# Three reorderings in a chain of transformer blocks: projection by tokens at the start of the mixers, modulation sums one projection later, stick-breaking scores between the decay levels

## The diff under test

The mixers begin with a projection by tokens (ia in the even mixer, the first half of v in the odd one). `norm_toks_pe` multiplies the first token tile with half of the weight, turns the second tile, and goes on with the other half; `second_tok_pe` does the second token tile. In the even mixer VectorE puts its half of the first tile ahead of the update of x of the second (`put_first`). In the first feed-forward and the even mixer each modulation sum comes one projection later. In the even mixer ScalarE takes the softplus of lf ahead of ga, the stick-breaking scores are computed and copied behind levels 5 and 6, log-keep is masked within level 7 (its sign is taken in a later subtraction), its sums follow the last level, and the head norms follow the exponential. LK and the output get buffers of their own or reused ones.

```diff
@@ -331,7 +331,7 @@
         f.ia, f.ga, f.vb = (sb("e" + x, [128, 2, 512], c=ph) for x in ("ia", "ga", "vb"))
         f.SC = sb("SC", [128, 2, 512], c=ph)
         f.K1, f.Q1, f.KT, f.S0 = (sb("e" + x, [128, 512], c=ph) for x in ("K1", "Q1", "KT", "S0"))
-        f.ZS, f.O = sb("ZS", [128, 4, 384], c=ph), sb("OE", [128, 2, 512], c=ph)
+        f.ZS, f.LK = (sb("e" + x, [128, 4, 384], c=ph) for x in ("ZS", "LK"))
     m.ffn = []
     for layer in range(2):
         with ExitStack() as ph:
@@ -965,6 +965,23 @@
         for t in range(2):
             norm_turn_pe(e, f, tag, t)
 
+    def norm_toks_pe(e, f, tag, name, w):
+
+        norm_turn_pe(e, f, tag, 0)
+        e.wait_ge(*at(tag, "act", 0))
+        e.wait_ge(*at(tag, "dve", 0))
+        e.wait_ge(*at("w", *name))
+        b = bank.take(e, name, 0, hold=True)
+        tok_pe(e, b, w[:, 0:4, :], 0, 512, f.HT, 0, 0, True, False)
+        norm_turn_pe(e, f, tag, 1)
+        tok_pe(e, b, w[:, 4:8, :], 0, 512, f.HT, 0, 4, False, True).then_inc(*pe(name, 0))
+        bank.drop(name, 0)
+
+    def second_tok_pe(e, f, name, w):
+        b = bank.take(e, name, 1)
+        tok_pe(e, b, w, 0, 512, f.HT, 1).then_inc(*pe(name, 1))
+        pe.leave("w", *name)
+
 
 
     def post_part_dve(e, o, row, f, hf, t):
@@ -982,7 +999,8 @@
             e.scalar_tensor_tensor(out=X[:, t, hs], in0=f.XN[:, t, hs], scalar=st[:, 2 + t:3 + t], in1=X[:, t, hs], op0=MUL,
                                    op1=ADD).then_inc(*dve(tag, "x", t, hf))
 
-    def post_norm_dve(e, o, row, f, tag, slot, between=(), last=None, parts=((0, 0), (0, 1), (1, 0))):
+    def post_norm_dve(e, o, row, f, tag, slot, between=(), last=None, parts=((0, 0), (0, 1), (1, 0)),
+                      put_first=False):
         for hf, t in parts:
             for what in between[2 * hf + t:2 * hf + t + 1]:
                 what(e)
@@ -993,8 +1011,11 @@
             post_part_dve(e, o, row, f, hf, 1)
         if last is not None:
             last(e)
+        if put_first:
+            norm_put_dve(e, f, tag, slot, 0, 0)
         post_x_dve(e, o, f, tag, 1)
-        norm_put_dve(e, f, tag, slot, 0, 0)
+        if not put_first:
+            norm_put_dve(e, f, tag, slot, 0, 0)
         scale_dve(e, f, tag, 1)
         norm_put_dve(e, f, tag, slot, 1, 1)
 
@@ -2439,7 +2460,7 @@
         e.wait_ge(*at("mx"))
         steps = iter((27, 28))
         out_pe(e, "out2", ((1024, 0),), F2.MX, lambda e: ada_sum_pe(e, next(steps)))
-        norm_pe(e, m.even, "even")
+        norm_toks_pe(e, m.even, "even", ("eia",), ring.tile(1024, 512, "eia"))
         end(pe, "pe", "second")
 
     def second_act(e):
@@ -2599,7 +2620,8 @@
             mx = F2.MX[:, 4 * hf:4 * hf + 4, :]
             own(e, dve)
             e.tensor_tensor(mx, mx, SG[hf][:, 1, :, :], ADD).then_inc(*dve("mx"))
-        post_norm_dve(e, "out2", 2, m.even, "even", 3, (lambda e: ada_step_dve(e, 28), lambda e: ada_step_dve(e, 29)))
+        post_norm_dve(e, "out2", 2, m.even, "even", 3, (lambda e: ada_step_dve(e, 28), lambda e: ada_step_dve(e, 29)),
+                      put_first=True)
         end(dve, "dve", "second")
 
 
@@ -2609,16 +2631,17 @@
     wie = T["even_w_in_3"][0]
     LEVELS = (0, 1, 2, 4, 8, 16, 32, 64)
     QL, KL = FE.XN[:, 0, :], FE.XN[:, 1, :]
-    LK = FE.XN[:, :, :].rearrange("p a d -> p (a d)")[:, 0:1536].rearrange("p (h t) -> p h t", h=4)
+    LK, OE = FE.LK, flat3(FE.qa).rearrange("p (t n) -> p t n", t=2)
 
     def flat4(x):
         return x[:, :, :].rearrange("p j t -> p (j t)")
 
     def even_sync(e):
-        for n, name in enumerate(("qa", "lf", "ia", "ga", "qb", "kb", "vb")):
+        for n, name in enumerate(("ia", "qa", "lf", "ga", "qb", "kb", "vb")):
             if n < 4:
                 ada_load(e, 30 + n)
-            ring.load(e, wie[:, 512 * n:512 * n + 512], 1024, 512, "e" + name)
+            c = 512 * ("qa", "lf", "ia", "ga", "qb", "kb", "vb").index(name)
+            ring.load(e, wie[:, c:c + 512], 1024, 512, "e" + name)
         out_sync(e, "oute", T["even_w_out_3"][0], ((1024, 0),), 34)
 
     def even_pool(e):
@@ -2638,6 +2661,7 @@
 
 
     STICK_AFTER = ((1, 2), (3, 4), (5,), (6,), (7,), (8,), (9,), ())
+    SCORES_AFTER = ((), (), (), (), (), (0, 1), (2, 3), ())
 
     def stick_piece_pe(e, s):
         name, i = (("eqb", s), ("ekb", s - 4), ("evb", s - 8))[min(s // 4, 2)]
@@ -2666,12 +2690,13 @@
 
     def even_pe(e):
         features(e, "even")
-        for n, name in enumerate(("eqa", "elf", "eia", "ega")):
-            ada_sum_pe(e, 29 + n)
-            if n < 2:
-                feats_pe(e, name, (name,), ring.tile(1024, 512, name), 4, FE.HT)
-            else:
-                toks_pe(e, name, (name,), ring.tile(1024, 512, name), FE.HT)
+        second_tok_pe(e, m.even, ("eia",), ring.tile(1024, 512, "eia"))
+        ada_sum_pe(e, 29)
+        for n, name in ((30, "eqa"), (31, "elf")):
+            feats_pe(e, name, (name,), ring.tile(1024, 512, name), 4, FE.HT)
+            ada_sum_pe(e, n)
+        ada_sum_pe(e, 32)
+        toks_pe(e, "ega", ("ega",), ring.tile(1024, 512, "ega"), FE.HT)
         stick_piece_pe(e, 0)
         for i, L in enumerate(LEVELS):
             for t in range(2):
@@ -2689,12 +2714,20 @@
                 ins.then_inc(*pe("scores", i, t))
             for s in STICK_AFTER[i]:
                 stick_piece_pe(e, s)
-        e.wait_ge(*at("evb", "out"))
+            for hd in SCORES_AFTER[i]:
+                b = bank.take(e, "zs", hd)
+                if hd == 0:
+                    e.wait_ge(*at("ekb", "out"))
+                e.matmul(b[:, 0:256], FE.kb[:, hd, 0:128], FE.qb[:, hd, :], start=True, stop=True, skip_group_check=True)
+                e.matmul(b[:, 256:384], FE.kb[:, hd, 128:256], FE.qb[:, hd, 128:256], start=True, stop=True,
+                         skip_group_check=True).then_inc(*pe("zs", hd))
+        e.wait_ge(*at("LK"))
         for hd in range(4):
-            b = bank.take(e, "zs", hd)
-            e.matmul(b[:, 0:256], FE.kb[:, hd, 0:128], FE.qb[:, hd, :], start=True, stop=True, skip_group_check=True)
-            e.matmul(b[:, 256:384], FE.kb[:, hd, 128:256], FE.qb[:, hd, 128:256], start=True, stop=True,
-                     skip_group_check=True).then_inc(*pe("zs", hd))
+            b = bank.take(e, "er", hd)
+            e.matmul(b[:, 0:256], C("LF"), LK[:, hd, 0:256], start=True, stop=False, skip_group_check=True)
+            e.matmul(b[:, 128:256], ones, LK[:, hd, 256:384], start=False, stop=True, skip_group_check=True)
+            e.matmul(b[:, 256:384], C("LF"), LK[:, hd, 256:384], start=True, stop=True, skip_group_check=True).then_inc(
+                *pe("er", hd))
         b = bank.take(e, "eKT")
         e.wait_ge(*at("K1Q1"))
         for hd in range(4):
@@ -2712,13 +2745,7 @@
                 if t:
                     ins = e.matmul(b[:, HC[hd]], FE.Q1[:, HC[hd]], FE.S0[:, HC[hd]], start=False, stop=True, skip_group_check=True)
             ins.then_inc(*pe("eo", t))
-        e.wait_ge(*at("LK"))
-        for hd in range(4):
-            b = bank.take(e, "er", hd)
-            e.matmul(b[:, 0:256], C("LF"), LK[:, hd, 0:256], start=True, stop=False, skip_group_check=True)
-            e.matmul(b[:, 128:256], ones, LK[:, hd, 256:384], start=False, stop=True, skip_group_check=True)
-            e.matmul(b[:, 256:384], C("LF"), LK[:, hd, 256:384], start=True, stop=True, skip_group_check=True).then_inc(
-                *pe("er", hd))
+        e.wait_ge(*at("evb", "out"))
         e.wait_ge(*at("A exp"))
         for hd in range(4):
             b = bank.take(e, "ev", hd)
@@ -2726,7 +2753,7 @@
             e.matmul(b[:, 128:256], FE.vb[:, 1, HC[hd]], FE.ZS[:, hd, 256:384], start=False, stop=True,
                      skip_group_check=True).then_inc(*pe("ev", hd))
         e.wait_ge(*at(("hne", 1), "out"))
-        turn_pe(e, "OTe", lambda t, k: FE.O[:, t, cols(k)], 4)
+        turn_pe(e, "OTe", lambda t, k: OE[:, t, cols(k)], 4)
         features(e, "OTe")
         steps = iter((33, 34))
         out_pe(e, "oute", ((1024, 0),), FE.HT, lambda e: ada_sum_pe(e, next(steps)))
@@ -2735,10 +2762,12 @@
 
     def even_act(e):
         features(e, "even")
+        for t in range(2):
+            e.wait_ge(*at(("eia",), t))
+            e.activation(FE.ia[:, t, :], bank(("eia",), t), ACT.Copy).then_inc(*act("eia", "out"))
+            act.leave("bank", ("eia",), t)
         copy_feats_act(e, "eqa", 4, lambda j, p: e.activation(FE.qa[:, j, :], p, ACT.Copy))
         copy_feats_act(e, "elf", 4, lambda j, p: e.activation(FE.lf[:, j, :], p, ACT.Copy))
-        copy_toks_act(e, "eia", lambda t, p: e.activation(FE.ia[:, t, :], p, ACT.Copy))
-        copy_toks_act(e, "ega", lambda t, p: e.activation(FE.ga[:, t, :], p, ACT.Silu))
         own(e, act)
         bcu = flat4(FE.bcu)
         e.activation(flat4(FE.ka), flat4(FE.lf), ACT.Sigmoid, scale=-1.0).then_inc(*act("eka"))
@@ -2747,39 +2776,40 @@
         e.activation(bcu, bcu, ACT.Exp, scale=-1.0).then_inc(*act())
```

(73 more changed lines are left out.)

## What the kernel has to compute

```python
def modulate(x, g, shift, scale):
    return (rmsnorm(x, g) * (1.0 + scale) + shift).astype(x.dtype)

def stick_breaking(q, k, v):      # per head, blocks of 128
    z = einsum('bhnqd,bhnkd->bhnqk', q * hd ** -0.5, k)
    lk = log_sigmoid(-z)          # strictly lower triangle on the diagonal block
    r = einsum('bhnqj,js->bhnqs', lk, incl) + acc
    a = exp(z + r)                # masked likewise
    return a @ v

def even_mixer(h, w_in, lb, norm_g, w_out):
    qa, fa, ia, ga, qb, kb, vb = jnp.split(h @ w_in, splits, axis=-1)   # 7 x 512 columns
    log_f = log_sigmoid(fa); k_a = sigmoid(-fa)     # lb is 0 for this layer
    o_a = hgrn2_scan(qa, log_f, k_a, ia)
    o_a = head_rmsnorm(o_a, norm_g) * jax.nn.silu(ga)
    return jnp.concatenate([o_a, stick_breaking(qb, kb, vb)], axis=-1) @ w_out

def odd_mixer(h, ...):
    qk, v, og, gates = jnp.split(h @ w_in, ...)     # 1024, 1024, 1024, 16 columns
    ...                                             # conv and silu on qk, mLSTM of 8 heads

for layer in range(2):
    sh_m, sc_m, g_m, sh_f, sc_f, g_f = jnp.split(silu(c) @ ada_w[layer] + ada_b[layer], 6)
    x = x + g_m * mixer(modulate(x, norm_mix_g[layer], sh_m, sc_m))
    x = x + g_f * conv_glu_ffn(modulate(x, norm_ffn_g[layer], sh_f, sc_f))
```

## Where the time went without the edit

| | before |
|---|---|
| time, median of 3 runs | 2546.22 us (2543.89 to 2552.05) |
| time of the profiled execution | 2542.5 us |
| its span | 2540.5 us |
| TensorE matmuls busy | 2288.7 us (90%) |
| VectorE busy | 872.3 us (34%) |
| ScalarE busy | 416.9 us (16%) |
| mean DMA rate | 258 GB/s |
| mean granted TensorE clock | 0.953 |

### One profiled run, no edit

How to read it: one execution, slowest core, us unless ns; L and a number is a source line. 1 busy time by engine, 2 the same in 40 slices (tenths; PEclk the granted TensorE clock), 3 DMA queues, 4 the chain that set the end, 5 groups by cost and what they waited for, 6 DMA issues and landing times. The chain is left out here.

```text
span 2540.5 us, 25065 instructions
## 1 busy us (share of the span) xinstructions
PE 2288.7 (90%) x9740; PEld 1310.2 (52%) x9740; DVE 872.3 (34%) x1800; ACT 416.9 (16%) x897; POOL 106.9 (4%) x74
## 2 busy tenths in 40 slices
PE   7999999888898888888879998898789999989998
PEld 4555343333333333333337677655648764647873
DVE  5665222111121122221236434654567301343201
ACT  1222110111111111111122321112321001222100
POOL 1000000000000000000000000000200000000000
PEclk8999999999999999999989999989989999999999
DMA  9766588999989999999977711465246543423441
GB/s 327 272 234 232 195 307 320 412 409 408 372 312 413 412 404 409 409 411 398 402 303 273 262 62 49 171 246 213 100 141 240 188 159 122 161 89 119 165 153 46
DMA packets 212253, 655.47 MB, mean 258 GB/s; under 512 B 8518, under 2 KB 13182, under 8 KB 195540
## 3 DMA queue, kind: packets, MB, share of 16 engines
q1 hardware_dynamic: 208368, 647.86, 67.2%
q0 software_dynamic: 1712, 3.60, 0.4%
q10 hardware_dynamic: 2004, 1.67, 0.2%
HBM read 652.05 MB, written 1.05 MB: 257 GB/s over the span
## 5 line engine op out<-in xcount | busy, mean ns | idle before, releaser
L1599 PE MATMUL ps<-w,XE 128*64 128x512 f32 x1536 | 365.9, 632 | 61.0 <-DMA w<-in_w_gate_up 57.5
L807 PE MATMUL ps<-HF,w 128*128 128x256 f32 x1408 | 309.6, 383 | 1.8 <-DVE CF L2897 1.8
L807 PEld LDWEIGHTS ps<-HF,w 128*128 128x128 f32 x1408 | 270.3, 192 | 41.6 <-issue 4.5
L1599 PEld LDWEIGHTS ps<-w,XE 128*64 128x64 f32 x1536 | 123.5, 145 | 289.0 <-issue 287.4
L1629 DVE TENSOR_TENSOR T<-ps,BB 128x512 f32<-128x512 f32 x64 | 44.3, 692 | 615.5 <-PE ps L1599 615.5
L625 DVE SCALAR_TENSOR_TENSOR AUX<-w,CS,AUX 128x512 f32<-128x512 f32 (+1 forms) x228 | 169.8, 745 | 8.1
L823 PE MATMUL ps<-w,AF 128*128 128x512 f32 x352 | 151.6, 593 | 1.8 <-DVE AF L2919 1.8
L807 PE MATMUL ps<-HT,w 128*128 128x256 f32 x640 | 148.2, 391 | 5.5 <-DVE dqk L2338 3.7
L1670 PE MATMUL ps<-GR,AT 128*64 128x512 f32 x256 | 121.3, 630 | 30.5 <-DMA AUX<-in_w_down 29.8
L823 PE MATMUL ps<-w,HT 128*128 128x512 f32 (+1 forms) x352 | 146.7, 571 | 0.3 <-DVE S L1444 0.3
L1670 PE MATMUL ps<-w,AT 128*64 128x512 f32 x512 | 119.9, 611 | 20.1 <-DMA w<-in_w_down 16.8
(11 more groups left out here) (580 smaller groups left out, 2570.3 us busy)
## 6 DMA issues: line engine op xcount, KB each, us to landing
w<-in_w_gate_up SPq DMA_DIRECT2D x96, 2048.0 KB, 15.8
w<-in_w_down SPq DMA_DIRECT2D x32, 2048.0 KB, 19.4
w<-in_ada_w SPq DMA_DIRECT2D x24, 2048.0 KB, 8.0
w<-in_ffn_w_in SPq DMA_DIRECT2D x20, 2048.0 KB, 8.0
w<-in_w_in SPq DMA_DIRECT2D x17, 2048.0 KB, 9.7
GR<-in_w_gate_up SPq DMA_DIRECT2D x16, 2048.0 KB, 18.2
AUX<-in_w_gate_up SPq DMA_DIRECT2D x16, 2048.0 KB, 23.0
GR<-in_w_down SPq DMA_DIRECT2D x16, 2048.0 KB, 10.1
```

Source lines behind the costliest of these rows:

```text
L807: ins = e.matmul(out_, w[:, k, c:c + n], HT[:, k, :], start=k == 0, stop=k == kc - 1, skip_group_check=True)
L1599: ins = e.matmul(b[j * n:j * n + n, :], FM.XE[:, side(x), 4 * kh + k, j * n:j * n + n], ring.tile(512, 1024, "gu", ex_, h, kh, x[0])[:, k, ...
```

## Timing with the edit

Run time stayed within half a per cent, down by 0.43%.

| | before | after |
|---|---|---|
| median of 20 runs, us | 2549.77 | 2541.03 |
| ratio to before | | 0.9957 (0.9943 to 0.9971) |
| span of the profiled execution, us | 2540.5 | 2541.2 |
| TensorE matmuls busy, us | 2288.7 | 2291.1 |
| mean granted clock | 0.953 | 0.954 |

A forecast was written before the change was run, and what follows sets the result against it. TensorE, busy nearly without a break, was taken to set the end, so each gap in its stream adds time. Terms 4 + 9 + 5 + 5 + 2 = 25 us, 24 kept, gave 2522 us, range 2511 to 2536.

The forecast's parts named there:

- the feed-forward: First feed-forward: the modulation sum that TensorE waited 5.6 us for comes one projection later, 5 us off.
- The opening of the even mixer: Start of the even mixer: half a token tile, 3.5 us, fills TensorE's 4.3 us wait for scaled x, 4 us off.
- The levels: Decay levels: softplus under the second token projection closes the 7.8 us wait before level 1, whose products speed up, 9 us.
- The tail: Last level to output projection: 2.4 us of score products move out, the 6.9 us log-keep wait mostly goes, 5 us.
- The odd mixer: Odd mixer: the 2.6 us wait and the put after it are partly covered, 2 us off.
- The other side: Tail: z's softplus and reloaded tables before level 7's mask, with slow clock, eat all gains, 2552 us; slower 0.04.

## Looking back

### Why the forecast of 24 us met 11

**The main cause.** Apart from one place the change gains about what was forecast, and in that place it gave back some two thirds of it: the even mixer's four modulation sums (TensorE's sums over the partitions, numbers 29 to 32, of the modulation products that VectorE has accumulated), moved one projection later. They made TensorE wait 5.2 us for the weights of lf and 7.8 us for the accumulated product number 32, 13.0 us, and the projections behind the waits began at a lower clock (0.80 granted from 1732 to 1738 us, 0.53 from 1756 to 1762 us). With only these sums put back ahead of their projections, the changed kernel took 2517.67 us, ratio to the kernel before 0.9866 (0.9843 to 0.9890), against 0.9957 (0.9943 to 0.9971) with them moved; the four projections took 65.4 us (1681.51 to 1746.91) instead of 81.1, and the way from the second block's output projection to the feed-forward 229.1 us instead of 247.7. With only these sums moved, the kernel before became slower: 1.0052 (1.0031 to 1.0073), with waits of 5.6 and 7.8 us.

**The step that failed.** The forecast priced the later sums for the feed-forward alone, where one had been waited for, 5.6 us, and had no term for the even mixer, where no sum was waited for before. A move that is free on TensorE there is not free for VectorE. It works in written order and must take sum n-1 out of PSUM before it accumulates number n, for n = 30 and 32. In the even mixer it had idle time, but its accumulation ends the use of a ring slot; the load queue, also in written order, stood at that slot and kept back the weights behind it. The Trainium skill, in "DMA: Bandwidth & Descriptors", section "Anatomy of one DMA — SWDGE (gpsimd) path", says that a semaphore wait happens on the issuing sequencer before dispatch and not in the DMA engines; the trace of the changed kernel agrees: no load is issued between 1692.37 and 1717.34 us, and two go out within 0.42 us when VectorE's accumulation ends. With the first of the four sums alone put back, the wait for the weights went and the wait of 7.8 us stayed (2532.6 us, ratio 0.9908).

**The same edit in two places.** In the feed-forward, before the change, a sum fell ahead of an accumulation that VectorE finished late, among its convolutions; one projection later no sum there is waited for, and the stretch went from 242.1 to 235.4 us: 6.8 us, forecast 5. In the even mixer the accumulations were ready in time and the sums were what VectorE waited for (10.15 and 20.95 us after the change, ahead of the first and the third).

**The opening of the even mixer.** Forecast: half a token tile fills the wait of 4.3 us for the second half's x, worth 4 us. The mechanism was right. With the sums put back, the way from the first turn to the end of the fourth projection took 65.4 us against 70.9 us before, 5.5 us less. The second turn no longer waits. Of the 5.5 us, 3.5 are waits: 4.32 and 1.76 us became 1.95 us, for ScalarE's part of the first token tile, and 0.64 us.

**The levels.** Forecast: 9 us, from the 7.8 us ahead of level 1 and its slow products. The waits for KL, the keys times a level's decay, fell from 13.7 us to 6.3 us; those left are the shorter ones, 2.3 us at most. Level 1's products follow without a wait and took 1.95 instead of 3.50 us, after:

```profile
1785.41 1.95 PE L2712 MATMUL ps<-XE 128*128 128x128 f32 x16
```
The stretch from the first piece to the last level gained only 4.9 us (71.7 to 66.8), and 6.6 us with the sums put back (65.1). The forecast had counted the score products that move in here, 2.4 us, as a gain of the tail and not as a cost of the levels (they took 2.6 us). There was also more slow clock at later levels: products that take 1.95 us took 3.01 and 2.57 us, and a value piece 8.20 us instead of 7.03, where before, apart from level 1, the only such place had products of 2.63 us and a piece of 4.71 instead of 3.62 us.

**The tail.** Forecast: 5 us, since the wait for log-keep (the masked logarithms that the stick-breaking attention sums up) mostly goes. This step failed too. The wait did not go: 7.7 us against 6.9 us. ScalarE's chain of absolute value, exponential and logarithm now runs alone ahead of it, as these rows of after show (start, us):

```profile
1840.82 1.48 ACT L2792 ACTIVATE eLK<-eZS 128x1536 f32<-128x1536 f32 x1
1842.34 1.48 ACT L2794 ACTIVATE eLK<-eLK 128x1536 f32<-128x1536 f32 x1
1843.84 1.28 ACT L2796 ACT_TABLE_LOAD   x1
1845.13 1.48 ACT L2796 ACTIVATE eLK<-eLK 128x1536 f32<-128x1536 f32 x1
```

The tail still shrank from 35.4 to 28.3 us, for another reason: the score products (2.6 us) are done before, and behind log-keep nothing is waited for longer than 2.1 us, where the exponential, now ahead of the head norms, was waited for 4.1 us. Of these 7.1 us, 3.1 come back at once: the output projection's first sum and half took 2.05 and 15.92 us instead of 1.10 and 13.90, and the stretch up to the feed-forward 40.6 us instead of 37.6, at a granted clock of 0.88 instead of 0.97. The same 40.6 us were measured with the sums put back, and 37.6 us in the kernel before with only the sums moved, so this goes with the new tail. In net the tail gave 4.0 us; that it came near the forecast 5 is luck.

**The odd mixer.** Forecast 2 us; its beginning gained 3.6 us (71.9 to 68.4). Waits of 2.6 and 1.8 us became one of 3.1 us, ahead of the first half tile, and the projections that came right behind the waits before took 21.08 instead of 23.74 us.

**The sum.** With the even sums put back, all from one execution: 5.5 for the opening, 6.6 for the levels, 4.2 for the tail with what follows it, 7.0 for the feed-forward and 3.6 for the odd mixer, 26.9 us against 25 forecast. The sizes of single terms erred by up to 2.4 us both ways and partly cancelled, which is luck as well; the missing term did not cancel.

**The other side.** The strongest way to a slower kernel was seen in level 7's mask behind the softplus of z, with its table loads. VectorE did wait 8.4 us there, but between the third projection and the output projection ScalarE made 8 table loads instead of 9, and the tail became shorter, so this did not set the outcome.

**What stays open.** From the second block's output projection to the odd mixer's `SEL` products, the kernel with the sums put back took 532.6 us against 561.2 us before, 28.6 us less: the 26.9 us above, and 1.7 us in the second block's output projection itself, which the change leaves as it is and whose first half took 15.39 instead of 17.05 us. Behind the `SEL` products it lost 3.3 us, where TensorE's work is the same in both; half of one projection there took 10.08 instead of 7.13 us, at a granted clock of 0.81 instead of 1.00. The profiled executions thus differ by 25 us, and the medians by 34.2 us (28 to 40 by the ratio): the profiled execution of the kernel before took 2542.5 us, 9.4 us less than the median of its runs beside the experiments. In which stage those 9.4 us lie is not shown. The lower clock behind each wait was seen, but its cost was not separated from the waits by an experiment. Nor was a kernel run that keeps the sums late and lets VectorE accumulate ahead of its puts.
